# Page-weighted sums of four cached sequences on TensorE column strips, softmax denominators of the prompt on VectorE

## What was changed

The four last decoding sequences leave VectorE: four of their pages at a time go through TensorE, each page in a column strip of its own (8 weights as the stationary side, the page as the moving side), summed in Z over a sequence; at its end ScalarE copies Z and TensorE picks out the heads. The product of PT and ones is gone from each step; VectorE adds up PT in `psum` instead, and TensorE multiplies `psum` by ones once per unit (`z`). ScalarE weights no pages. The page buffers are three pairs for VectorE and one buffer of four pages for TensorE (five pairs before), and small tiles move into free places.

```diff
         UN = GR * HP
-        RING = 5
-        OWN = 2
+        RING = 3
+        SRING = 1
+        STAGES = 3
...
-        stage = [s.sb(f"stage{i}", [P, AW]) for i in range(4)]
         xh = [s.sb(f"xh{i}", [P, 512]) for i in range(2)]
         vpage = [s.sb(f"vpage{i}", [P, 2, AW]) for i in range(RING)]
+        spage = [s.sb(f"spage{i}", [P, 4, AW]) for i in range(SRING)]
+        psum = s.sb("psum", [P, 2, 512])
...
+        PAIRS = SEQS * PAGES // 2
+        BATCHES = (NB - SEQS) * PAGES // 4
+        QUADS = PAGES // 4
+        strip_at = [None] * (STEPS + TAIL)
...
-            p1 = p1_end[i] - (p1_end[i - 1] if i else first[1])
-            return (n * 2.1 + n * 3.4) / 1000 + 0.3 + 1.2 * p1 + 7.1 * len(y_at[i])
-
-        spare = [max(0.0, pe_us(i) - (1.2 * (p1_end[i] - (p1_end[i - 1] if i else first[1])) if i < STEPS else 0) - 0.7 * len(y_at[i]))
-                 for i in range(STEPS + TAIL)]
+            return slot2(i)[3] * 3.9 / 1000 + 0.3 + 1.2 * p1_at(i) + 7.1 * len(y_at[i]) + (strip_at[i] is not None)
...
+        for i in range(STEPS):
+            middle.append(so_far + spread[i] / 2)
+            so_far += spread[i]
+        for m in range(BATCHES):
+            at += 1
+
+        copy_at[STEPS] = NB - SEQS - 1
+
+        def vector_us(i):
+            add = 1.25 * slot2(i - 1)[3] / 512 if 0 < i <= STEPS else 0
+            return 1.2 * p1_at(i) + add + 0.7 * len(y_at[i])
+
+        spare = [max(0.0, pe_us(i) - vector_us(i)) for i in range(STEPS + TAIL)]
         total, so_far, pair_end = sum(spare[:-1]), 0.0, []
...
+        fetch = [((pair_step[k - RING] if k >= RING else -1), 1, k) for k in range(PAIRS)]
+        fetch += [((strip_step[m - SRING] if m >= SRING else -1), 0, m) for m in range(BATCHES)]
+        fetch.sort()
...
                 g, hp = u // HP, u % HP
+                if u and j == 1:
+                    here.append(("z", u - 1, 0))
...
+                here.append(("p", copy_at[i - 1], 0))
...
+                    for j in range(4):
+                        page = sp.value_load(pages[b:b + 1, at + j:at + j + 1], min_val=0, max_val=N_PHYS - 1)
+                        sp.dma_start(spage[k % SRING][:, j, :], io["cache_v"][bass.ds(page * P, P), :]).then_inc(sp_in[k % SRING], 16)
             sp.wait_ge(used, USED_ALL)
             sp.dma_start(keep["QT_x"][:], io["h1"][0:P, :]).then_inc(soon["x"], 16)
             sp.dma_start(KT[:, 3, 0:D], io["norm_g"][1, :].partition_broadcast(P)).then_inc(soon["g_row"], 16)
@@ -971,6 +1004,19 @@
...
+                elif kind == "p":
+                    b = SEQS + a
+                    spread = T[:, 0:AH].rearrange("p (c j) -> p c j", j=2)
+                    nc.scalar.activation(keep["s_dec"][0:64, 4 * b:4 * b + 4], spread[0:64, :, 0], ACT.Copy)
+                    nc.scalar.activation(keep["s_dec"][64:128, 4 * b:4 * b + 4], spread[64:128, :, 1], ACT.Copy).then_inc(evac, 1)
+                elif kind == "z":
+                    if a:
+                        act.wait_ge(gated, a)
+                    for q, u in copy_unit.items():
+                        if u == a:
+                            act.wait_ge(turned, p_turn[q] + 1)
+                    nc.scalar.activation(rc[:], T[:], ACT.Ln).then_inc(evac, 1)
+                    act.wait_ge(evac, e + 1)
+                    nc.scalar.activation(rc[:], rc[:], ACT.Exp, scale=-1.0).then_inc(inverted, 1)
                 elif kind == "c":
...
-            def invert(u):
-                act.wait_ge(used, 2 * first[u + 1])
-                if u:
-                nc.scalar.activation(rc[:], Z[:], ACT.Ln).then_inc(z_free, 1)
-                act.wait_ge(z_free, u + 1)
-                nc.scalar.activation(rc[:], rc[:], ACT.Exp, scale=-1.0).then_inc(inverted, 1)
-
-            def scale_page(k, j):
-                act.wait_ge(vp_in[slot_of[k]], 32 * (use_no[k] + 1))
-                for h in range(AH):
-                    part = vpage[slot_of[k]][:, j, h * AD:(h + 1) * AD]
-                    p = 2 * (k % 32) + j
-                    op = nc.scalar.activation(part, part, ACT.Copy, scale=keep["scores"][:, k // 32, h, p:p + 1])
-                op.then_inc(scaled, 1)
+            def strips(q):
+                act.wait_ge(stripped, QUADS * (q + 1))
+                act.wait_ge(gated, copy_unit[q])
+                nc.scalar.activation(rc[:], Z[:], ACT.Copy).then_inc(strips_out, 1)
 
-                if i > 1 and i - 1 == first[unit_of[i - 1]]:
-                    invert(unit_of[i - 1] - 1)
+                if i in copy_at:
+                    strips(copy_at[i])
-                for k, j in scale_at[i]:
-                    scale_page(k, j)
...
+            def add_weights(i):
+                u, j, lo, n = slot2(i)
+                if j == 0:
+                    return
+                if j == 1 and u:
+                    dve.wait_ge(turned, z_turn[u - 1] + 1)
+                dve.wait_ge(exped, 2 * (i + 1))
+                now = PT[i % 3]
+                if j > 1:
+                    dve.wait_ge(summed, i)
+                    nc.vector.tensor_tensor(psum[:, :, lo:512], psum[:, :, lo:512], now[:, :, 0:n], ALU.add).then_inc(summed, 1)
+                elif lo:
+                    nc.vector.tensor_copy(psum[:, :, 0:lo], PT[(i - 1) % 3][:, :, 0:lo]).then_inc(summed, 1)
+                    nc.vector.tensor_tensor(psum[:, :, lo:512], PT[(i - 1) % 3][:, :, lo:512], now[:, :, 0:n], ALU.add).then_inc(summed, 1)
+                else:
+                    for hh in range(2):
+                        nc.vector.tensor_tensor(psum[:, hh, :], PT[(i - 1) % 3][:, hh, :], now[:, hh, :], ALU.add).then_inc(summed, 1)
...
-                    if k in act_no:
-                        dve.wait_ge(scaled, 2 * (act_no[k] + 1))
-                    else:
-                        nc.vector.tensor_tensor(split(here), split(here), w, ALU.mult).then_inc(weighed, 1)
-                        dve.wait_ge(weighed, dve_no[k] + 1)
+                    nc.vector.tensor_tensor(split(here), split(here), w, ALU.mult).then_inc(weighed, 1)
...
+                    if i:
+                        add_weights(i - 1)
                     if i and i == first[unit_of[i]]:
                         gate(unit_of[i] - 1)
-                    if i > 1 and i - 1 == first[unit_of[i - 1]]:
-                        normalise(unit_of[i - 1] - 1)
+                    if i > 2 and i - 2 == first[unit_of[i - 2]]:
+                        normalise(unit_of[i - 2] - 1)
...
+                elif kind == "p":
+                    pe.wait_ge(p_const, 10)
+                    pe.wait_ge(strips_out, a + 1)
+                    for c in range(4):
+                        op = nc.tensor.matmul(T[:, 2 * c:2 * c + 2], rc[:, c * P:(c + 1) * P], pick[:, 2 * c:2 * c + 2], start=True, stop=True)
+                elif kind == "z":
+                    pe.wait_ge(summed, first[a + 1])
+                    for hh, rows in enumerate(halves):
+                        op = nc.tensor.matmul(T[rows, :], keep["ones"][:, 0:AD], psum[:, hh, :], start=True, stop=True, skip_group_check=True)
...
-                    pe.wait_ge(z_free, u)
                 for hh, rows in enumerate(halves):
                     h = 2 * hp + hh
-                    nc.tensor.matmul(O[rows, lo:512], V[:, j, h * AD:(h + 1) * AD], PT[i % 3][:, hh, 0:n], start=j == 0, stop=last, skip_group_check=True)
-                for hh, rows in enumerate(halves):
-                    nc.tensor.matmul(Z[rows, lo:512], keep["ones"][:, 0:AD], PT[i % 3][:, hh, 0:n], start=j == 0, stop=last,
-                                     skip_group_check=True).then_inc(used, 1)
+                    op = nc.tensor.matmul(O[rows, lo:512], V[:, j, h * AD:(h + 1) * AD], PT[i % 3][:, hh, 0:n], start=j == 0, stop=last, skip_group_check=True)
+                op.then_inc(used, 1)
+
+            def page_strips(m):
+                b, at = SEQS + m // QUADS, 4 * (m % QUADS)
+                if m == 0:
+                    pe.wait_ge(p_const, 10)
+                    for strip in range(4):
+                        nc.tensor.matmul(Z[32 * strip:32 * strip + 32, :], none, keep["scores"][:, 0, :, :].rearrange("p h g -> p (h g)"),
+                                         start=True, stop=True, skip_group_check=True)
+                elif m % QUADS == 0:
+                    pe.wait_ge(strips_out, m // QUADS)
+                pe.wait_ge(sp_in[m % SRING], 64 * (m // SRING + 1))
+                for strip in range(4):
+                    op = nc.tensor.matmul(Z[32 * strip:32 * strip + AH, :], keep["scores"][:, b, :, at + strip], spage[m % SRING][:, strip, :],
+                                          start=m % QUADS == 0, stop=m % QUADS == QUADS - 1, skip_group_check=True)
+                op.then_inc(stripped, 1)
+                if strip_at[i] is not None:
+                    page_strips(strip_at[i])
```

More of the change, by code:

```diff
@@ L744, in attend @@
         UN = GR * HP
-        RING = 5
-        OWN = 2
+        RING = 3
+        SRING = 1
+        STAGES = 3
```

(162 more changed lines are left out.)

3 lines of the change are left out of this document (2 added, 1 removed).

## The program it belongs to

```python
def one_block(args):                       # prompt: 8 heads, head size 64
    i, qi, ci = args
    return fox_block(qi, k, v, ci, c, i * Q_BLOCK + jnp.arange(Q_BLOCK), kpos)
...
def fox_block(q, k, v, cq, ck, qpos, kpos):
    s = jnp.einsum('bqhd,bkhd->bhqk', q, k).astype(F32) * (q.shape[-1] ** -0.5)
    s = s + cq.swapaxes(1, 2)[:, :, :, None] - ck.swapaxes(1, 2)[:, :, None, :]
    s = jnp.where(kpos[None, :] <= qpos[:, None], s, -jnp.inf)
    p = jax.nn.softmax(s, axis=-1)
    return jnp.einsum('bhqk,bkhd->bqhd', p.astype(v.dtype), v)
...
def fox_sample(q, k, v, logf, kc, vc, lfc, page_table):   # decoding: pages from a cache
    ...
    v_all = jnp.concatenate([vc[page_table].reshape(DB, past, H, Dh).astype(v.dtype), v], 1)
```

## Where the time went without the edit

| | |
|---|---|
| time, median of 3 runs (lowest to highest) | 3444.05 us (3440.18 to 3445.83) |
| the profiled execution: time, span | 3443.15 us, 3441.4 us |
| mean granted TensorE clock, profiled execution | 0.966 |
| the attention, first score to last page sum | about 1015 to 1943 us of the span |
| busy from 1090 to 1960 us (870 us): TensorE, VectorE, ScalarE | 828.1, 695.0, 479.4 us |
| TensorE's longest named wait there, on VectorE's maxima | 18.7 us in 30 waits |
| TensorE's wait there for the last normalised rows | 8.3 us, once |

### Profiler output for the unedited kernel

One profiled execution on the slowest core, in us unless ns is written; L12 is line 12 of the kernel. 1 busy time (PEld: TensorE's weight loads), 2 busy tenths in 40 slices (PEclk: granted clock), 3 DMA queues, 4 the chain that ended last, 5 costly groups with the idle time before them and its releaser, 6 DMA issues. The chain is left out here.

```text
span 3441.4 us, 44460 instructions
## 1 busy us (share of the span) xinstructions
PE 3198.6 (93%) x14057; PEld 1756.8 (51%) x14057; DVE 2076.3 (60%) x3076; ACT 1054.1 (31%) x2538; POOL 153.0 (4%) x280
## 2 busy tenths in 40 slices
PE   2999999999959999999998899999999999995998
PEld 0444444444434443433333367767776777663443
DVE  1687787878867878878887514443444344433334
ACT  1111111111027455565557132322232222322221
POOL 0000000000021100100000000000000000000000
PEclk8999999999979999999999899999999999997999
DMA  5566676666655755655665620000000000015463
GB/s 198 176 188 199 192 211 190 186 204 203 186 172 178 225 166 178 206 160 161 192 181 168 219 110 13 24 12 12 12 24 12 12 12 24 12 7 146 158 205 121
DMA packets 233122, 452.27 MB, mean 131 GB/s; under 512 B 37690, under 2 KB 61242, under 8 KB 231915
## 3 DMA queue, kind: packets, MB, share of 16 engines
q1 hardware_dynamic: 192714, 371.70, 35.4%
q10 hardware_dynamic: 28816, 40.42, 3.5%
q0 software_dynamic: 11424, 38.28, 3.3%
HBM read 394.32 MB, written 55.98 MB: 131 GB/s over the span
## 5 line engine op out<-in xcount | busy, mean ns | idle before, releaser
L524 PE MATMUL ep_PJ<-ep_w,ep_xT 128*128 128x512 f32 x1792 | 782.6, 595 | 10.4 <-ACT ep_xT L384 10.4
L524 PEld LDWEIGHTS ep_PJ<-ep_w,ep_xT 128*128 128x128 f32 x1792 | 337.9, 191 | 420.7 <-issue 414.3
L1830 PE MATMUL mb_B<-ml_w_zo,mp_xT 128*128 128x512 f32 x1024 | 446.4, 594 | 0.0
L445 DVE TENSOR_TENSOR ep_kpage<-ep_kpage,ep_q_bc 128x1024 f32<-128x1024 f32 x256 | 311.1, 1215 | 133.4 <-DMA ep_kpage<-in_cache_k_dram 133.4
L453 DVE TENSOR_REDUCE g_scores<-ep_kpage 128x1024 f32 (+1 forms) x256 | 311.2, 1216 | 11.5 <-DVE ep_kpage L445 3.3
L1830 PEld LDWEIGHTS mb_B<-ml_w_zo,mp_xT 128*128 128x128 f32 x1024 | 192.1, 190 | 230.2 <-issue 229.6
L1176 DVE TENSOR_TENSOR at_acc<-at_acc,at_vpage 128x1024 f32<-128x1024 f32 x240 | 293.7, 1224 | 16.2 <-ACT at_vpage L1075 6.5
L1060 ACT ACTIVATE at_PT<-at_S,g_negc 128x512 f32<-128x512 f32 (+3 forms) x320 | 181.1, 617 | 293.4 <-PE at_S L1279 293.3
L1075 ACT ACTIVATE at_vpage<-at_vpage,g_scores 128x64 f32<-128x64 f32 x1008 | 252.0, 339 | 50.4 <-DMA at_vpage<-in_cache_v_dram 40.3
L1123 DVE TENSOR_REDUCE at_mpart<-at_S 128x2 f32<-128x1024 f32 (+3 forms) x160 | 170.2, 1064 | 136.3 <-PE at_S L1251 90.0
L1843 PE MATMUL mb_B<-mp_xT,kv_V_first 128*128 128x128 f32 x2048 | 251.8, 289 | 0.0
(11 more groups left out here) (484 smaller groups left out, 3589.5 us busy)
## 6 DMA issues: line engine op xcount, KB each, us to landing
ep_kpage<-in_cache_k_dram SPq DMA_DIRECT2D x512, 256.0 KB, 3.0
at_vpage<-in_cache_v_dram SPq DMA_DIRECT2D x512, 256.0 KB, 3.0
ep_w<-in_even_w_in_dram SPq DMA_DIRECT2D x8, 1796.0 KB, 22.3
ep_x<-in_x_prompt_dram SPq DMA_DIRECT2D x16, 512.0 KB
scratch_mix<-ep_mixed SPq DMA_DIRECT2D x16, 512.0 KB, 3.0
at_xh<-in_x_prompt_dram POOLq DMA_DIRECT2D x32, 256.0 KB, 3.7
at_stage<-scratch_mix POOLq DMA_DIRECT2D x32, 256.0 KB, 4.1
scratch_h<-at_xh POOLq DMA_DIRECT2D x32, 256.0 KB, 3.8
```

Source lines behind the costliest of these rows:

```text
L445: nc.vector.tensor_tensor(kpage[i][:], kpage[i][:], q_bc[r][:].unsqueeze(1).to_broadcast([P, 2, AW]), ALU.mult).then_inc(pr[i], 1)
L524: op = nc.tensor.matmul(BANK[name][:], xT[r][:, k, :], w[:, k, COL[name]:COL[name] + 512], start=k == 0, stop=k == KC - 1)
L1830: op = nc.tensor.matmul(B[banks[m]][:], xT[:, k, :], w_zo[:, k, col + 512 * m:col + 512 * m + 512], start=k == 0, stop=k == KC - 1)
```

## Measured

The edit cost 1.5% of the run time.

The kernel after takes 3494.11 us (3490.67 to 3506.16, 4 runs) against 3444.15 us (3440.18 to 3445.83, 4 runs) for the kernel before: a ratio of 1.0153, 95% interval 1.0125 to 1.0181. It is 50 us slower, where 24 us less were forecast. Its profiled execution took 3490.69 us, with a span of 3488.3 us and a mean granted clock of 0.956.

A forecast was written before the change was run, and what follows sets the result against it. TensorE was taken to bound the attention, busy 828 of 870 us. Terms -127 + 16 + 51 + 20 + 15 - 5 gave -30 us, taken as -24 for multiplying waits: 3420 us, range 3396 to 3450.

The forecast's parts named there:

- the product with ones: In the attention's steps, removing this product from TensorE's list saves about 127 us, 0.95 us each at full width.
- 31 steps: Last unit and last step of other units: scores-exponentials chain of 2.75 us, so 0.4 instead of 0.95 us returns; minus 16 us.
- strips: 64 added batches on TensorE's column strips in the attention, 0.6 to 1.0 us each, 38 to 64 us in all.
- denominators once per unit and the picking of heads: Added TensorE work in the attention: sixteen denominators at 0.95 us make 15 us, picking heads 5 us.
- the term for waits: Longer preparation, longer chain ahead of the last projection and waits for the single strip buffer: 15 us together.
- The strongest other way: Strips do not overlap, a batch costs 1.9 us, page waits add 20 us: about 3485 us; slower given 0.15.
- its slack: VectorE in the attention trades 128 pairs for about 144 additions, some 85 us less, so it keeps its slack.
- ScalarE's relief: In the attention, ScalarE's lighter work gives perhaps 5 us.

## Review

### Why the prediction was wrong

**The main cause of the 50 us.** TensorE takes the batches of strip products in its fixed order from one buffer of four pages, and where TensorE had to wait, the refilled buffer let the next batch start only 8.1 to 12.0 us (median 8.5) after the first of a batch's products. Where less other work lay between two batches, TensorE stopped: 17 times, 59.8 us in all, where the kernel before had no such wait. These stops, and about 30 us that TensorE lost at its lower clock around them (1.2 instead of 2.4 GHz), outweigh the 41 us of TensorE's work that the change saved. With the same work and the batches merely put at steps farther apart, the stops were 13.6 us and the kernel took 3441.06 us, 53 us less; with the refills left out there were no stops, and it took 3408.21 us.

**The saving of TensorE's work was right, one term of it by luck.** The forecast had the product with ones at -127 us (its own widths and 0.95 us make 129), of which 16 us would not come back because in 31 steps scores and exponentials form a chain; strips +51, denominators once per unit and the picking of heads +20: together -40 us. Measured in time at 2.4 GHz: ones -135, the remaining product with the values +19, strips +64, denominators and picking +19, page sums that VectorE no longer hands over -7, small items -1: -41 us. The 19 us are near the forecast 16 for another reason. From its start to the next work a full-width product with the values went from 0.91 to 1.01 us in nearly every step, also where a strip batch comes next, which waits for no exponentials; why is not shown. The chain itself shows as TensorE's waits for exponentials in those 31 steps, and they rose only from 0.8 to 6.2 us. A batch held TensorE 1.00 us from its start to the next work, the upper end of the forecast 0.6 to 1.0 us.

**The step that failed is the term for waits.** A longer preparation, a longer chain ahead of the last projection and the waits for the single buffer were put at 15 us together, and 6 us more were added to the sum because waits tend to multiply; no refill time was worked out. The stops for pages alone were 59.8 us, and idle time grew by 61 us in all (46.3 to 107.0). The kernel before showed what was needed to see it: page transfers that landed in about 3 us each, now four to a batch, and steps of 3.14 us, which the change would shorten. The average room per batch, about 15 us (984 us over 64), hides that the rule that places the batches avoids the projection steps, so that they bunch up between them.

**A term was missing: the clock.** Stretches at 1.2 GHz in the attention rose from 30.7 to 105.8 us, worth 30 us by estimate. They come with the stops: 75.1 us of them began during a stop for pages or within 1.5 us after one, and 30.7 us remain beside these. After the stop of 7.92 us the batch took 1.91 instead of 1.06 us, and the granted clock from 1200 to 1300 us was 0.86; with the refills left out the same stretch was at 1.00. The Trainium skill, TensorE: Matmul & The Clock Gate, section "HAM oscillation — how this bites in real kernels", describes a kernel whose waits for DMA drop the clock to half, so that the work after each wait is slow as well. By that section a stop costs more than its length, and the trace agrees: 61 us of added idle time came with 30 us of low clock.

**The strongest other way had nearly the right time for the wrong reason.** It said 3485 us (its terms add up to nearer 3490) if the strips did not overlap and a batch cost 1.9 us. They did overlap: the records of a batch span 1.06 us. Ten of the 64 took about 1.9 us, at the low clock, nine of them right behind a stop. The waits for pages that it added at 20 us were three times as long.

**VectorE and ScalarE.** VectorE kept its slack, as forecast: TensorE's wait for its maxima was 15.7 us, against 18.7 us before. ScalarE's relief gave nothing that shows: TensorE's waits for the exponentials were 6.5 us, against 4.9 us before.

**What stays open.** A second whole strip buffer was not tried. With the batches spaced, 14 us of stops and 28 us of low clock remain. Of the 60.9 us at 1.2 GHz there, 13.7 us began at a stop for pages and 16.5 us lie at the start of the attention, ahead of the first batch; what brought the others was not tried. Why some pages took 6 us to land and not 3 was not tried either; the DMA engines moved 247 GB/s around the start of the longest stop.

### What to carry to other kernels

When work with fresh data is put into an engine that bounds the stage and takes its list in order, work out the refill of its buffer (release, issue, transfer) and compare it with the shortest distance between two uses, not with the average. With one buffer that distance is the design, so space the uses by it. Count a stop of TensorE more than once: here 61 us of added idle time came with 30 us of low clock.

### What the runs showed that was not expected

- Halving the issue time of four page transfers (3.3 to 1.6 us, medians over the refills that stopped TensorE) shortened the refill by only about half a microsecond (8.5 to 7.9 us from batch to batch): the batch then started 4.5 instead of 3.1 us after the last issue. Four pages of 256 KB in about 6 us are some 170 GB/s, within the 155 to 230 GB/s that this stage moves in all, by stretches of 100 us in the kernel after. The Trainium skill, DMA: Bandwidth & Descriptors, section "Issuing engines are not separate DMA queues", says that the time to initiate a transfer is usually small beside the transfer. The trace agrees in part: an issue took 0.5 us without the reading of the page number and 1.1 us with it, against about 3 us to land, and taking the reading out gave back 11 us of 50.
- Products on parts of the columns ran side by side, two as well as four. In the output projection of the kernel after, four products of 512 columns on all 128 columns of the array (two records each) follow one another in 3.44 us, 0.86 us each:

```profile
1977.88 3.60 PE L1402 MATMUL at_S<-g_w_out,at_yA 128*128 128x512 f32 x8
1981.32 3.60 PE L1402 MATMUL at_S<-g_w_out,at_yB 128*128 128x512 f32 x8
```

  Two products on the two column halves held TensorE 0.91 to 0.96 us in the kernel before, and four on four strips hold it 1.00 us, where one after another they would take 3.4 us. The 1.9 us a batch of the other way were the cost with two side by side, and not without overlap.
